# First merge branch in three split passes, turned window values, transposed broadcasts and fixed first expert blocks in a two-layer diffusion block

**Trace summary.** The page is one execution under the profiler, slowest core; times in us unless marked ns, Lnnn a source line. Parts: engine busy times, 40 slices in busy tenths (PEclk is TensorE's granted clock), DMA queues, the critical chain, the costliest instruction groups (busy, mean ns, idle before and its releaser), DMA issues.

```text
span 3331.8 us, 49560 instructions
## 1 busy us (share of the span) xinstructions
PE 3089.7 (93%) x14848; PEld 2208.0 (66%) x14848; DVE 1757.1 (53%) x2509; ACT 1348.1 (40%) x1971; POOL 635.4 (19%) x759
## 2 busy tenths in 40 slices
PE   6899999999998999999999599999998799999995
PEld 3468877899655776666666446877764576666663
DVE  2354471222263766666666536462425576776665
ACT  2353351111134555555555435352212355555543
POOL 0000300000052332222222000020004233333331
PEclk9999999999999999999999799999999899999998
DMA  7320113333318999999999610112332899999995
GB/s 259 100 89 8 54 48 106 133 133 134 135 60 334 351 365 350 348 352 358 358 349 345 198 52 1 36 46 88 95 130 108 328 360 341 342 350 351 339 338 177
DMA packets 223554, 703.57 MB, mean 211 GB/s; under 512 B 55650, under 2 KB 103940, under 8 KB 169268
## 3 DMA queue, kind: packets, MB, share of 16 engines
q1 hardware_dynamic: 174628, 596.20, 47.0%
q0 software_dynamic: 47376, 100.60, 12.1%
q10 hardware_dynamic: 1440, 5.24, 0.4%
HBM read 669.93 MB, written 98.31 MB: 231 GB/s over the span
## 4 chain that ended last, share of the span: by engine, by line
PE 64%; DMA 25%; DVE 5%; ACT 2%; issue 2%; POOL 1%; SPq 1%; ACTq 0%; POOLq 0%; DVEq 0%
DMA region_v<-in_w_exp_up 11%; DMA ring<-in_w_exp_up 10%; PE ps L824 6%; PE ps L831 6%; PE ps L832 6%; PE ps L833 6%; PE ps L906 5%; PE ps L853 5%; PE ps L876 4%; PE ps L1111 4%; PE ps L877 4%; PE ps L878 4%; PE ps L1016 3%; PE ps L1037 3%; DMA region_k<-in_w_exp_up 2%
## 5 line engine op out<-in xcount | busy, mean ns | idle before, releaser
L876 PE MATMUL ps<-region_h_split,region_q_split 128*128 128x512 f32 x846 | 349.1, 413 | 69.0 <-DVE ring_split L1556 28.2
L2011 POOL DMA_INDIRECT acc<-region_q,idx_out x141 | 226.0, 1603 | 931.9 <-DVE region_q L1593 432.0
L853 PEld LDWEIGHTS ps<-con,region_c 128*128 128x128 f32 x1686 | 225.5, 167 | 121.3 <-issue 80.4
L1201 ACT ACTIVATE region_h<-ps 128x256 f32<-128x256 f32 x141 | 54.0, 383 | 570.8 <-PE ps L878 570.8
L833 PE MATMUL ps<-region_x_split,ring_split 128*128 128x384 f32 (+2 forms) x800 | 282.2, 353 | 0.0
L853 PE MATMUL ps<-con,region_c 128*128 128x128 f32 x1686 | 252.5, 278 | 19.5 <-DMA region_c<-h_rows,idx_in 13.7
L1556 DVE TENSOR_TENSOR ring_split<-ring,region_h_split 128x1024 fp32r<-128x1024 f32 x210 | 244.4, 1218 | 31.1 <-ACT region_h_split L1178 30.8
L906 PE MATMUL ps<-ring,region_c 128*128 128x512 f32 x560 | 252.0, 593 | 1.0 <-DVE region_c L1568 1.0
L876 PEld LDWEIGHTS ps<-region_h_split,region_q_split 128*128 128x128 f32 x846 | 160.0, 189 | 118.2 <-DVE ring_split L1556 36.1
L1178 ACT ACTIVATE region_h_split<-ring 128x1024 fp32r<-128x1024 f32 x210 | 206.4, 1047 | 37.9 <-DMA ring<-in_w_exp_up 37.8
L877 PE MATMUL ps<-ring_split,region_q_split 128*128 128x512 f32 x560 | 219.2, 392 | 0.0
(11 more groups left out here) (329 smaller groups left out, 6763.9 us busy)
## 6 DMA issues: line engine op xcount, KB each, us to landing
ring<-in_w_exp_gate SPq DMA_DIRECT2D x70, 1024.0 KB, 8.9
ring<-in_w_exp_up SPq DMA_DIRECT2D x70, 1024.0 KB, 33.4
ring<-in_w_exp_down SPq DMA_DIRECT2D x70, 1024.0 KB, 32.7
ring<-in_w_mod SPq DMA_DIRECT2D x24, 2048.0 KB, 8.0
region_k<-in_w_exp_gate SPq DMA_DIRECT2D x36, 1024.0 KB, 8.5
region_k<-in_w_exp_up SPq DMA_DIRECT2D x36, 1024.0 KB, 33.2
region_k<-in_w_exp_down SPq DMA_DIRECT2D x36, 1024.0 KB, 32.3
region_v<-in_w_exp_gate SPq DMA_DIRECT2D x35, 1024.0 KB, 8.4
```

Source lines behind the costliest of these rows:

```text
L853: last = nc.tensor.transpose(ps[0:t.shape[1], at:at + t.shape[0]], t, ident[0:t.shape[0], 0:t.shape[0]])
L876: mm(m_gu[s], xT_hi[s][:, k, :], high, start=k == 0, stop=False)
L2011: pool.indirect_dma_start(ACC[s], bass.IndirectOffsetOnAxis(ap=idx_out[:, s:s + 1], axis=0), yb[:, s, :], None, bounds_check=TOK - 1, oob_ ...
```

**Timings so far.**

| | before |
|---|---|
| median of three runs | 3339.31 us |
| profiled execution, its own time | 3333.68 us |
| span of its trace | 3331.8 us |
| mean granted clock of TensorE | 0.979 |
| TensorE matmul (PE) busy | 3089.7 us, 93% |
| VectorE (DVE) busy | 1757.1 us, 53% |
| ScalarE (ACT) busy | 1348.1 us, 40% |
| GpSimd (POOL) busy | 635.4 us, 19% |
| chain that ended last, by engine | PE 64%, DMA 25%, DVE 5% |

**Reference program.**

```python
D_MODEL = 1024
SEQ = 512
DEPTH = 2
...
CTX_LEN = 256
...
N_EXPERTS = 64
TOP_K = 8
...
MOE_BLOCK = 128
...
def rmsnorm(x, g):
    xf = x.astype(jnp.float32)
    y = xf * lax.rsqrt(jnp.mean(xf * xf, axis=-1, keepdims=True) + NORM_EPS)
    return (y * g.astype(jnp.float32)).astype(x.dtype)
...
def merge_branches(gate_logits, y_mla, y_pool, y_swa, w_br_mla, w_br_pool, w_br_swa, w_out):
    g_mla, g_pool, g_swa = jnp.split(jax.nn.sigmoid(gate_logits), N_BRANCHES, axis=-1)
    merged = g_mla * (y_mla @ w_br_mla) + g_pool * (y_pool @ w_br_pool) + g_swa * (y_swa @ w_br_swa)
    return merged @ w_out
...
def token_mixers(h_lat, h_ctx, ctx_out, w_in, g_mla_q, g_mla_kv, w_mla_uq, w_mla_ukv, w_pool, pool_scale,
                 swa_sink, w_br_mla, w_br_pool, w_br_swa, w_out, rope_mla, rope_swa):
    B, S, _ = h_lat.shape
...
    cq, ckv, kr, u, qs, ks, vs, gl = in_proj(h_lat, w_in, 0, 8)
    q_nope, q_rope = mla_queries(cq, g_mla_q, w_mla_uq)
    k_nope, v_mla = mla_keys(ckv, g_mla_kv, w_mla_ukv)
    q_rope = apply_axial_rope(q_rope, rope_mla)
    k_rope = apply_axial_rope(kr[:, :, None, :], rope_mla)[:, :, 0, :]
    qs = apply_axial_rope(qs.reshape(B, S, SWA_Q_HEADS, SWA_HEAD_DIM), rope_swa)
    ks = apply_axial_rope(ks.reshape(B, S, SWA_KV_HEADS, SWA_HEAD_DIM), rope_swa)
    vs = vs.reshape(B, S, SWA_KV_HEADS, SWA_HEAD_DIM)
...
    y_mla = mla_latent_attention(q_nope, q_rope, k_nope, k_rope, v_mla, ck_nope, ckr, cv_mla)
    y_pool = multiscale_pool(u, w_pool, pool_scale)
    y_swa = swa_latent_attention(qs, ks, vs, cks, cvs, swa_sink)
    y_lat = merge_branches(gl, y_mla, y_pool, y_swa, w_br_mla, w_br_pool, w_br_swa, w_out)
...
        return y_lat, None
...
    cy_mla = mla_attend(cq_nope, cq_rope, ck_nope, ckr, cv_mla).reshape(B, C, MLA_WIDTH)
...
    cy_swa = swa_context_attention(cqs.reshape(B, C, SWA_Q_HEADS, SWA_HEAD_DIM), cks, cvs, swa_sink)
...
def moe_ffn(h, w_router, router_bias, w_eg, w_eu, w_ed, w_sg, w_su, w_sd):
    T, D = h.shape
    scores = jax.nn.sigmoid((h @ w_router).astype(jnp.float32))
    sel = scores + router_bias.astype(jnp.float32)
    grp_score = lax.top_k(sel.reshape(T, N_GROUPS, EXPERTS_PER_GROUP), 2)[0].sum(-1)
    grp_idx = lax.top_k(grp_score, TOPK_GROUPS)[1]
    grp_mask = jnp.any(grp_idx[:, :, None] == jnp.arange(N_GROUPS)[None, None, :], axis=1)
    sel = jnp.where(jnp.repeat(grp_mask, EXPERTS_PER_GROUP, axis=1), sel, -jnp.inf)
    idx = lax.top_k(sel, TOP_K)[1]
    wts = jnp.take_along_axis(scores, idx, axis=1)
    wts = wts / jnp.sum(wts, axis=-1, keepdims=True) * ROUTED_SCALE
    A = T * TOP_K
    flat_e = idx.reshape(-1)
    flat_w = wts.reshape(-1)
    order = jnp.argsort(flat_e)
    sorted_e = flat_e[order]
    counts = jnp.bincount(flat_e, length=N_EXPERTS)
    padded = (counts + MOE_BLOCK - 1) // MOE_BLOCK * MOE_BLOCK
    pad_end = jnp.cumsum(padded)
    pad_start = pad_end - padded
    start = jnp.cumsum(counts) - counts
    dest = pad_start[sorted_e] + jnp.arange(A) - start[sorted_e]
    n_rows = -(-(A + N_EXPERTS * (MOE_BLOCK - 1)) // MOE_BLOCK) * MOE_BLOCK
    n_blocks = n_rows // MOE_BLOCK
    row_tok = jnp.full((n_rows,), T, jnp.int32).at[dest].set((order // TOP_K).astype(jnp.int32))
    row_w = jnp.zeros((n_rows,), h.dtype).at[dest].set(flat_w[order].astype(h.dtype))
    block_e = jnp.minimum(jnp.searchsorted(pad_end, jnp.arange(n_blocks) * MOE_BLOCK, side='right'), N_EXPERTS - 1)
    h_pad = jnp.concatenate([h, jnp.zeros((1, D), h.dtype)], axis=0)
    def expert_block(args):
        tok, e = args
        xb = h_pad[tok]
        return (jax.nn.silu(xb @ w_eg[e]) * (xb @ w_eu[e])) @ w_ed[e]
    y = lax.map(expert_block, (row_tok.reshape(n_blocks, MOE_BLOCK), block_e)).reshape(n_rows, D)
    routed = jnp.zeros((T + 1, D), h.dtype).at[row_tok].add(y * row_w[:, None])[:T]
    shared = (jax.nn.silu(h @ w_sg) * (h @ w_su)) @ w_sd
    return routed + shared
...
def reference(x, c, ctx, c_ctx, w_mod, b_mod, g_mix, g_ffn, w_in, g_mla_q, g_mla_kv, w_mla_uq, w_mla_ukv,
...
    for i in range(DEPTH):
        last = i == DEPTH - 1
        mod_lat = (jax.nn.silu(c) @ w_mod[i] + b_mod[i])[:, None, :]
        mod_ctx = (jax.nn.silu(c_ctx) @ w_mod[i] + b_mod[i])[None, None, :]
        sh1, sc1, gt1, sh2, sc2, gt2 = jnp.split(mod_lat, N_MOD, axis=-1)
        csh1, csc1, cgt1, csh2, csc2, cgt2 = jnp.split(mod_ctx, N_MOD, axis=-1)
        h_lat = rmsnorm(x, g_mix[i]) * (1 + sc1) + sh1
        h_ctx = rmsnorm(xc, g_mix[i]) * (1 + csc1) + csh1
        y_lat, y_ctx = token_mixers(h_lat, h_ctx, not last, w_in[i], g_mla_q[i], g_mla_kv[i], w_mla_uq[i],
                                    w_mla_ukv[i], w_pool[i], pool_scale[i], swa_sink[i], w_br_mla[i],
                                    w_br_pool[i], w_br_swa[i], w_out[i], rope_mla, rope_swa)
        x = x + gt1 * y_lat
        f_lat = (rmsnorm(x, g_ffn[i]) * (1 + sc2) + sh2).reshape(B * S, D)
        moe_args = (w_router[i], router_bias[i], w_exp_gate[i], w_exp_up[i], w_exp_down[i],
                    w_sh_gate[i], w_sh_up[i], w_sh_down[i])
        if last:
            x = x + gt2 * moe_ffn(f_lat, *moe_args).reshape(B, S, D)
        else:
            xc = xc + cgt1 * y_ctx
            f_ctx = (rmsnorm(xc, g_ffn[i]) * (1 + csc2) + csh2).reshape(B * C, D)
            f_out = moe_ffn(jnp.concatenate([f_lat, f_ctx], axis=0), *moe_args)
            x = x + gt2 * f_out[:B * S].reshape(B, S, D)
            xc = xc + cgt2 * f_out[B * S:].reshape(B, C, D)
    return rmsnorm(x, g_final)
```

**Change tried.** It does the following:

- The first branch's products in the merge use three passes, all but the very first of a layer. ScalarE rounds the branch's output into pieces of free memory, VectorE forms the remainders, and the branch's weights are split like the others'.
- The values of the windowed attention are computed with weights standing and tokens moving, written to memory and turned by six transposes.
- Broadcast vectors, and the pieces of the modulation vector, are made by transposes in place of float32 matmuls; VectorE sums four partial rows after the second kind.
- The first four blocks of each layer belong to experts 0 to 3, so their weights and row lists don't depend on the table. The first block's weights load after the last output projection, the second's after the last router scores, and the other two after the last shared expert product. The table lists what is left.
- The first latent key products wait for one normalised piece at a time, and the order of some shared-expert jobs, the last rotation of the keys and two merge jobs is different.

```diff
...
@@ -206,9 +206,10 @@
             add("ckv", l, c, drain="act", panel=("ckv", l))
         add("kr", l, drain="act", panel=("ckv", l))
         more_modulation(("rk", (l,), dict(drain="dve")))
-        add("krp", l, drain="dve")
         for c in range(3):
             add("cq", l, c, drain="act", panel=("cq", l))
+            if c == 0:
+                add("krp", l, drain="dve")
         more_modulation(*[("kn", (l, j), dict(drain=alt[j % 2], panel=("ukv", l))) for j in range(2)],
                         ("rq", (l,), dict(drain="dve")))
         for j in range(2, 4):
@@ -229,6 +230,8 @@
             add("qs", l, c, drain="act", panel=[("qs", l), ("qs_high", l)])
             if c:
                 add("qsp", l, c - 1, drain="dve")
+            else:
+                add("vsT", l, drain="act")
         add("u", l, 0, drain="act", panel=("u", l))
         add("qsp", l, 3, drain="dve")
         for c in range(1, 4):
@@ -242,7 +245,7 @@
                          for c in range(2) for k, e in (("g", "act"), ("b", "dve"))]
                 if n2 == 0:
-                    jobs4 = [jobs4[i] for i in ((0, 2, 1, 3) if b else (1, 0, 3, 2))]
+                    jobs4 = [jobs4[i] for i in ((0, 2, 1, 3) if b else (1, 0, 2, 3))]
                 add(jobs4[0][0], *jobs4[0][1], **jobs4[0][2])
                 more_modulation(*jobs4[1:3])
                 add(jobs4[3][0], *jobs4[3][1], **jobs4[3][2])
@@ -290,14 +293,15 @@
         add("tab", l, drain="dve", buf="E")
         if folded(l):
             shared(0, ("sd",))
+        shared(2, ("sT",))
         shared(1, ("sd",))
-        shared(2, ("sT",))
         for n in range(4, N):
             shared(n, ("sg",))
+            shared(n - 1, ("sT",))
             shared(n - 2, ("sd",))
-            shared(n - 1, ("sT",))
+        shared(N - 1, ("sT",))
         shared(N - 2, ("sd",))
-        shared(N - 1, ("sT", "sd"))
+        shared(N - 1, ("sd",))
         add("moe", l)
         if not folded(l):
             for s in streams:
...
@@ -388,6 +398,21 @@
         y_hi, y_lo = ({b: v.rearrange("p (c n) -> p c n", c=4) for b, v in parts.items()} for parts in (
             {1: VY_r[:, 3072:6144], 2: Q_r[:, 0:3072]}, {1: Q_r[:, 0:3072], 2: VY_r[:, 0:3072]}))
+
+        y0_small = [nc.alloc_sbuf_tensor_at(f"y0_split{i}", [P, TOK // 2], F32R, offset=at)[:] for i, at in enumerate(small_at)]
+        y0_hi = {True: [C_r[:, 1536 + 384 * i:1920 + 384 * i] for i in range(4)] + [C_r[:, 4096:4480]] + y0_small,
+                 False: [C_r[:, at:at + SEQ] for at in (1536, 2048, 2560, 4096)]}
+        y0_lo = VY_r[:, 3072:6144].rearrange("p (c n) -> p c n", c=4)
+
+        def split_rows(b, everything):
+
+            if not everything:
+                return [(CTX, SEQ, [(y0_hi[False][k] if b == 0 else y_hi[b][:, k, CTX:TOK],
+                                     (y_lo[b] if b else y0_lo)[:, k, CTX:TOK]) for k in range(4)])]
+            half = TOK // 2
+            return [(half * i, half, [(y0_hi[True][2 * k + i] if b == 0 else y_hi[b][:, k, half * i:half * i + half],
+                                       (y_lo[b] if b else y0_lo)[:, k, half * i:half * i + half]) for k in range(4)])
+                    for i in range(2)]
         def gate_weights(n):
...
@@ -747,10 +778,6 @@
                 sl = L[l]
-                sp.wait_ge(filled, names["o", l, A[-1]].fill)
-                sp.wait_ge(tab_ready, l + 1)
-                n_blocks = sp.value_load(tab[0:1, 2 * TABN:2 * TABN + 1], min_val=1, max_val=max_blocks(l))
-
                 def load_gate_up(e, s):
                     for g, w in enumerate((w_exp_gate, w_exp_up)):
                         sp.dma_start(wgu[s][:, g, :, :].rearrange("p k n -> p (k n)"),
@@ -765,13 +792,18 @@
                 def expert(n):
                     return sp.value_load(tab[0:1, bass.ds(n, 1)], min_val=0, max_val=E - 1)
-                for n in range(2):
-                    load_gate_up(expert(n), n)
-                    load_down(expert(n), n)
+                sp.wait_ge(filled, names["o", l, A[-1]].fill)
+                load_gate_up(0, 0)
+                load_down(0, 0)
+                sp.wait_ge(filled, names["r", l, A[-1]].fill)
+                load_gate_up(1, 1)
+                load_down(1, 1)
                 sp.wait_ge(filled, names["sd", l, A[-1]].fill)
                 for n in range(2, DEPTH_W):
-                    load_gate_up(expert(n), n)
-                    load_down(expert(n), n)
+                    load_gate_up(n, n)
+                    load_down(n, n)
+                sp.wait_ge(tab_ready, l + 1)
+                n_blocks = sp.value_load(tab[0:1, 2 * TABN:2 * TABN + 1], min_val=1, max_val=max_blocks(l))
                 with sp.If(DEPTH_W < n_blocks):
                     sp.wait_ge(sl["gu_part"], 4)
                     load_gate_up(expert(DEPTH_W), 0)
@@ -816,11 +848,13 @@
             def chunks(buf, k, w):
                 return buf[:, 0:k * w].rearrange("p (k n) -> p k n", k=k)
-            def project(ps, weight, src, everything, rows=P):
+            def project(ps, weight, src, everything, rows=P, ready=None):
                 pieces = [(0, 0, TOK // 2), (512, TOK // 2, TOK // 2)] if everything else [(0, CTX, SEQ)]
                 for at, tok, n in pieces:
                     for k in range(len(weight)):
+                        if ready and at == 0:
+                            ready(k)
                         last = mm(ps[0:rows, at:at + n], weight[k], src[k][:, tok:tok + n],
                                   start=k == 0, stop=k == len(weight) - 1)
                 return last
@@ -935,8 +969,7 @@
                 elif kind == "mod":
                     after(pe, "modr", *a)
-                    for j in range(4):
-                        last = mm(ps[:, 2 * j:2 * j + 2], modrow(*a)[:, j * P:j * P + P], cst("sel2"), start=True, stop=True)
+                    last = turn(ps, [(j * P, modrow(*a)[:, j * P:j * P + P]) for j in range(4)])
                 elif kind == "h":
                     l, k = a
                     pe.wait_ge(xn_ready, NT * (l + 1))
...
@@ -1051,8 +1083,11 @@
                     last = mm(ps[:, 0:SEQ], cst("perm16"), src[:, CTX:TOK], start=True, stop=True)
                 elif kind == "vs":
                     w = weights2(a[0], "ks", SWKV, SWKV)
-                    for t in range(NT):
-                        last = project3(ps[:, t * P:t * P + P], rows2(t * P, P), w)
+                    for at, tok, n in ((0, 0, TOK // 2), (512, TOK // 2, TOK // 2)):
+                        last = project3(ps[:, at:at + n], w, rows2(tok, n))
+                elif kind == "vsT":
+                    after(pe, "vs", a[0])
+                    last = turn(ps, [(t * P, VT[:, t * P:t * P + P]) for t in range(NT)])
                 elif kind in ("u", "pm"):
                     l, j = a
                     streams = ((0, SEQ), (512, CTX))[:2 if l < DEPTH - 1 else 1]
@@ -1080,27 +1115,24 @@
                                 w.append((piece[:, 256 * k + cc * P:256 * k + cc * P + P], ring_r[:, lo:lo + P]))
                         for col, tok, n in [(0, 0, TOK // 2), (512, TOK // 2, TOK // 2)] if full(l, kind) else [(0, CTX, SEQ)]:
                             last = project3(ps[:, col:col + n], w, rows2(tok, n))
-                    elif b == 0:
+                    elif b == n2 == cc == 0:
                         w = chunks(buf[:, 2048:3072], 4, 256)
-                        if n2 == cc == 0:
-                            after(pe, "yT", l, "m", NT - 1)
+                        after(pe, "yT", l, "m", NT - 1)
                         last = project(ps, [w[:, k, cc * P:cc * P + P] for k in range(4)], [Ym[:, k, :] for k in range(4)],
                                        full(l, kind))
                     else:
-                        pe.wait_ge(y_low, 8 * l + 4 * b)
+                        pe.wait_ge(y_low, y_no(l, b, 3))
                         pe.wait_ge(w_low, GATE_PANELS * l + gate_panel(l, n2, b) + 1)
                         at = SLOT * (panel_no["merge", l, n2, b] % RING) + cc * P
                         w = [(ring_r[:, at + 3072 + 256 * k:at + 3072 + 256 * k + P],
                               ring_r[:, at + 2048 + 256 * k:at + 2048 + 256 * k + P]) for k in range(4)]
-                        for col, tok, n in [(0, 0, TOK // 2), (512, TOK // 2, TOK // 2)] if full(l, kind) else [(0, CTX, SEQ)]:
-                            y = [(y_hi[b][:, k, tok:tok + n], y_lo[b][:, k, tok:tok + n]) for k in range(4)]
-                            last = project3(ps[:, col:col + n], w, y)
+                        for i, (tok, n, y) in enumerate(split_rows(b, full(l, kind))):
+                            last = project3(ps[:, 512 * i:512 * i + n], w, y)
                 elif kind == "bc":
                     l, which, s = a
                     pe.wait_ge(setup_dve, 2 * l + 2)
                     for k in range(DK):
```

(96 more changed lines are left out.)

**Outcome.** The edit saved 1.6% of the run time.

The changed kernel takes 3285.83 us, the median of four runs (3277.23 to 3286.8), against 3337.32 us for the kernel before on the same chip. The medians differ by 51.5 us, 1.5%. The ratio estimated from all the runs is 0.9836, with a 95% interval from 0.9822 to 0.9851: 1.6% faster. The profiled execution took 3285.14 us, its trace spans 3283.3 us, and TensorE's mean granted clock is 0.978.

A forecast was written before the change was run, and what follows sets the result against it. TensorE was taken to set the end almost everywhere outside the expert stretches, where no gain was counted. Four pieces of TensorE work save 43 us and the expert starts about 6, giving 3290 us, range 3270 to 3312.

The forecast's parts named there:

- First branch in three passes: Merge: products of 768 columns fall from 5.36 to 4.1 us; saves 9 us in the first layer, 6 in the second.
- Window values: Window attention: 48 wide products and six transposes replace 144 narrow ones taking 16 us; saves 7 us in each layer.
- Broadcasts and modulation pieces: Vector broadcasts fall from 1.8 to 1.04 us, saving 9 us over twelve; modulation pieces save 5 us over twenty.
- Fixed first blocks and reordering: Expert starts: two experts' weights load before the routing table exists; with the reordered shared expert, about 6 us saved.
- early loads mostly fill idle time: Expert starts: next two experts still wait for shared expert and token gather, so early loading mostly fills time that was idle.
- The strongest way to the other side: Early weights slow slot lists and gathers, splits hold TensorE at each panel, eating 43 us and 10 more: 3350 us; slower 0.02.

**Why the prediction was right.**

The prediction was 3290 us with a range of 3270 to 3312; 3285.83 us was measured. The main cause of the gain is as forecast: TensorE does less work in the token mixers, where it runs almost without a pause (busy for 362.0 of 368.0 us in the first layer's merge before the change). Cut at TensorE's milestones, the profiled executions differ by 48.5 us, and 41.5 of them lie between the start of a layer and its output projection. The expert stretches, where the DMA engines are busy at 9 tenths or more, took 802.1 and 673.8 us before and 802.2 and 676.8 after.

**First branch in three passes: 15 us forecast, 10.6 measured.** With this part alone undone the kernel took 3296.45 us, 10.6 more. In the first layer a product of 768 columns fell from 5.36 to 4.27 us. The forecast took 4.1, since it left out the slower first of the 24 matmuls (0.26 us from its start to the next one's, against 0.17). So seven save 7.6 us there and not 9. In the second layer, two thirds of the first's saving were assumed, 6 us. A product of 512 columns fell from 3.43 to 2.72 us, which makes 5.0 for seven. With the part undone this layer's merge took only 3.4 us longer, but at a granted clock of 1.00 against 0.99; against another trace at 1.00 it took 5.0 longer. The rows give 12.6 us in all. The Trainium skill's page FP8 and Floating Point Precision, in TensorE Precision Notes, counts four passes for true float32; the trace agrees roughly, with 0.67 us for a float32 product of 384 columns beside 0.17 us for one pass of the split product.

**Window values: 14 us forecast, 10.5 measured** when that part alone was undone (3296.31 us), and 12.9 by the stretches of that trace (5.6 and 7.3). 144 products of 128 columns took 16.0 us at 0.11 us each, though one of three times the columns takes 0.17: narrow products pay for more than their columns. Forty-eight wide ones took 8.3 us and six transposes 0.8, as priced.

**Broadcasts and modulation pieces: 14 us forecast; 9.2 measured** when undone (3295.07 us), in runs that spread over 12 us. A broadcast of eight transposes takes 0.93 us in the chain (3.71 for four) against 1.8, and a modulation piece 0.44 against 0.79. So each shortened by more than priced: twelve times 0.86 and twenty times 0.35 are 17.3 us, and the whole shows less. (For the pieces the forecast had 0.29 us each, which makes 5.8 and not 5.) The size of this part in the whole stays uncertain by some 6 us.

**The sum is better than its terms.** The forecast had 43 us for these three. By the rows they are 12.6, 13.8 (twice 16.0 less 8.3 and 0.8) and 17.3, together 43.7, and the mixers' stretches fell by 41.5. The first branch was priced too high and the broadcasts too low; that the two errors cancel is luck.

**Fixed first blocks and reordering: 6 us forecast, 4.3 and 2.2 measured** when each was undone alone (3290.13 and 3288.04 us). The traces have 9.8 us less at the two expert starts. The size was about right, but one step of the reasoning was wrong. It said that early loads mostly fill idle time. In fact they make room in the second layer: they move 6 MB of weights away from the end of the slot lists. In the chain, the last scatter's landing takes 1.7 us instead of 5.1, and the load of the list 2.7 us instead of 6.45. With the fixed blocks kept and only these loads held back until the table was there, landing and list took 4.6 and 6.0 us again, and the kernel 3293.09 us. The second layer's first gathered rows were then turned 138.6 us after its output projection began, as with the blocks taken from the table (138.8); with early loads it was 132.5. Independence from the table as such gained nothing there. The Trainium skill's page DMA: Bandwidth & Descriptors, in Queues, rings and completion order, says that a DMA engine takes turns between the queue rows with work; a short list slowed by bulk weights on another queue agrees with that. The reordering has a price that the forecast didn't see: it issues the next two blocks' weights 1.7 us before the second layer's first gather, which then took 10.5 us. With the old order they came after it, and it took 4.0.

**The strongest way to the other side did not come.** It had the early weights slowing the slot lists and gathers, and the splits holding TensorE up. The early weights did slow the scatters issued beside them: the one issued with the second block's weights landed after 5.9 us, where most take 2.1. But more than twenty follow it, and the last landed 2.4 us after its issue began, so nothing waited for the slow ones. The first gather took 10.5 us against 10.0 before. Of the splits, TensorE's waits for VectorE at a panel sum to 1.9 us in the first layer's merge after the change, and to 4.6 us in the second's both before and after it.

**What stays open.** The five parts, undone one by one, sum to 10.6 + 10.5 + 9.2 + 4.3 + 2.2 = 36.8 us of the 51.5 by the medians. By the ratios to the kernel before (0.988, 0.9875, 0.9867, 0.9856 and 0.9845 against 0.9836) they sum to 47.7 of 54.7 us. Each has an uncertainty of some 5 us, which is enough for either gap but doesn't prove that nothing else is in it. The second layer's expert products took 3.0 us longer after the change. Over all eight traces that stretch lies between 673.8 and 676.8 us, with no order by what was changed, so it isn't put down to the change.

**What to carry to other kernels.**

Where one engine runs almost without a pause, its work can be priced row by row: start-to-start paces of the trace gave the size of each saving within about a third, before anything was built. Prefer few wide products to many narrow ones, and transposes to float32 products with an identity. Before a stage that waits for small transfers, look at which bulk transfers are issued just ahead of them, and move those earlier or later. When two traces are compared stretch by stretch, compare the granted clock of the stretch too: in the second layer's merge it hid 1.6 us of the 5.0 that the first branch saves.

**What the runs showed of the hardware.**

After the wait for the first gather of the second layer TensorE starts at half its clock, and how long it stays there differs between kernels with the same sequence of products. The timeline of the changed kernel:

```profile
2547.70 1.97 PE L887 MATMUL ps<-con,region_c 128*128 128x128 f32 x8 [12.35 <-DMA region_c<-h_rows,idx_in]
...
2553.51 0.63 PE L910 MATMUL ps<-region_h_split,region_q_split 128*128 128x512 f32 x1
...
2558.24 0.40 PE L911 MATMUL ps<-region_k_split,region_q_split 128*128 128x512 f32 x1
```

and its busy time between 2540 and 2560 us (PE, PEld, DVE, ACT, POOL, granted clock, DMA share, GB/s):

```profile
2540.00:2560.00 20.00, 9.88 (x32) 7.92 (x33) 3.90 (x4) 1.02 (x1) 5.32 (x7) 0.57 0.99 398
```

A granted clock of 0.57 over the stretch is the 1.2 GHz level for most of its products. They then take 0.63 us each and start 0.43 apart, where at 2.4 GHz they take 0.40 and start 0.23 apart. Of the first 48 such products, 17 are slow in the traces before and after the change, 25 with the first blocks taken from the table again, and 6 with the fixed blocks kept and the weights held back until the table was there. At 0.2 us each, the 19 between the last two are 3.8 us, almost the 4.0 by which these two differ from the first turn of gathered rows to the first expert down product (26.3 and 22.3 us). The Trainium skill's page TensorE: Matmul & The Clock Gate, in Part 1, has the same two levels and says that the point of change differs from run to run. The two levels agree with these traces; as each is one execution of another kernel, they don't show how far repeated runs of one kernel differ. A difference of a few us at such a start may be the clock's and says little of a change by itself.
